# A decoder layer on eight cores: first norm's vector spread by TensorE, pooled sums by a scan, other PSUM banks for one group, last blocks normed singly

### What does this kernel compute?

```python
def rms_norm(x, g):
    y = xf * lax.rsqrt(jnp.mean(xf * xf, axis=-1, keepdims=True) + EPS)
    return (y * g.astype(jnp.float32)).astype(x.dtype)

POOL_WINDOWS = (2, 4, 8, 16)             # trailing mean-pool windows, one per channel group

def pool_mixer(u, pool_w, pool_scale):
    cs = cumulative sum of uf over the tokens
    for gi, w in enumerate(POOL_WINDOWS):          # 128 channels each
        outs.append((c[:, 1:] - prev) / cnt - uf[..., sl])   # trailing mean minus token
    mixed = jnp.einsum('bsgc,gcd->bsgd', pooled, pool_w)
    return mixed.reshape(B, S, POOL_WIDTH) * pool_scale

xn = rms_norm(h, norm_mix_g)
proj = xn @ w_in                                   # u_pool | q | k | v
h = h + concat([pool_mixer(u_pool), dilated_mixture_attention(q, k, v)]) @ w_out
hn = rms_norm(h, norm_ffn_g)
h = h + (silu(hn @ w_gate) * (hn @ w_up)) @ w_down
gate = sigmoid(rms_norm(h, norm_ple_g) @ w_ple_gate)
h = h + gate * (p @ w_ple_proj)
return rms_norm(h, final_norm_g)
```

### What does the change do?

- First norm: instead of 1 MB of the norm's vector, already repeated for 128 partitions, one row of 8 KB is loaded ahead of the first block of x. TensorE spreads it by four float32 matmuls of a column of ones against 512 columns each, and ScalarE copies the four banks to SBUF.
- The pooled products of group c = 1 (the third in order) take banks 3, 4 and 5 in turn instead of the common ring of three.
- The windowed sums of c = 3 and c = 2 are made by one running-sum scan of 512 tokens (add the new token, subtract the one that leaves), with a small sum for its start, instead of 4 or 3 adds; c = 1 and 0 keep their adds. The planned times of `PY` and `M` follow.
- Each eviction into `uT` is one instruction of 512 columns instead of four of 128.
- The attention items of the last head of the second group and of all heads of the third start 4.3 us later in the next stretch, in the plan's time.
- End: block 6 of the second half is normed by itself during block 7's products, with a table load before its root and one after; block 7 squares its first 1,536 columns before the last sum and only 512 after it, has its table loaded before that, and is multiplied and stored in two halves.

```diff
--- before.py
+++ after.py
@@ -163,7 +163,8 @@
         at(a, "NB", key[0], key[1])
         at(a2 - 2.0, "NBS", key[0], key[1])
         for i in range(0, 16, 2):
-            items(a2 + 1.0 + (b2 - a2) * i / 16, [(key[0], key[1], i), (key[0], key[1], i + 1)])
+            first = 1.0 if key[0] == 1 and key[1] < 3 else 5.3
+            items(a2 + first + (b2 - a2 - first + 1.0) * i / 16, [(key[0], key[1], i), (key[0], key[1], i + 1)])
     last_items = seg[-1][2]
     start = t
     for c in (3, 2, 1, 0):
@@ -171,9 +172,10 @@
         for r in range(4):
             t = fill(t, FILL, "U", c, r)
         for n in range(4):
-            tp = t + 1.3 + n * (0.75 * (c + 2))
+            took = 0.75 * (c + 2) if c < 2 else 2.2
+            tp = t + 1.3 + n * took
             at(tp, "PY", c, n)
-            tm = tp + 0.75 * (c + 2) + 0.6
+            tm = tp + took + 0.6
             at(tm, "M", c, n)
             at(tm + 0.4, "E", ("M", c, n))
             if n == 3:
@@ -301,6 +303,17 @@
             at(T + FILL + 0.05, "E", ("LG", t, b, s))
             T += FILL
             T = fill(T, FILL / 8, "LP", t, b, s)
+        if (t, b) == (1, 6):
+            for n, step in enumerate((("HS", t, "Y", b), ("TBL", EXPSET), ("HR", t, "Y", b), ("TBL", SIGSET))):
+                at(T + 2.0 + 0.1 * n, *step)
+            at(T + 3.9, "HM", t, "Y", b)
+            at(T + 6.5, "YS", t, b)
+            continue
+        if (t, b) == (1, 7):
+            for n, step in enumerate((("TBL", EXPSET), ("HA", t, b), ("HS", t, "Y", b), ("HR", t, "Y", b), ("HM", t, "Y", b),
+                                      ("YS", t, b))):
+                at(T + 0.1 + n, *step)
+            continue
         at(T + 2.0, "HS", t, "Y", b)
         if b % 2 == 1:
             at(T + 4.2, "TBL", EXPSET)
@@ -418,12 +431,15 @@
 
 
 def place_psum():
-    ring_a = ring_h = ring_m = ring_t = 0
+    ring_a = ring_h = ring_m = ring_t = ring_p = 0
     item_n = 0
     held = []
     for s in ORDER:
         k = s[0]
-        if k in ("V2", "K2", "Q2", "V", "K", "Q", "U", "UH", "M"):
+        if k == "M" and s[1] == 1:
+            where = (3 + ring_p % 3, 0, 512)
+            ring_p += 1
+        elif k in ("V2", "K2", "Q2", "V", "K", "Q", "U", "UH", "M"):
             where = (ring_a % 3, 0, 512)
             ring_a += 1
         elif k == "TR":
@@ -548,6 +564,8 @@
         fdif, fexp = ([small(f"{n}{i}", [128, 12], F32) for i in range(2)] for n in ("fdif", "fexp"))
         fwgt, *ffac = (small(n, [128, 12], F32) for n in ("fwgt", "ffac0", "ffac1"))
         t16 = small("t16", [128, 16], F32)
+        ybias = small("ybias", [128, 1], F32)
+        usum = small("usum", [128, 1], F32)
         XA = 2 * K1 + 320
         TAIL = XA + 64 * K1
         RING = TAIL + 16 * K1
@@ -573,6 +591,8 @@
         H = sb("H", [128, KC, 256], BF16, R + 40 * K1)
         K2 = [sb(f"K2_{i}", [128, 4, 512], BF16, R + 48 * K1 + 4096 * i) for i in range(2)]
         Q2 = sb("Q2", [128, 4, 256], BF16, R + 56 * K1)
+        grow = sb("grow", [1, D], F32, R + 48 * K1)
+        ones = sb("ones", [1, 128], F32, R + 56 * K1)
         V2 = [sb(f"V2_{i}", [128, 4, 512], BF16, R + 58 * K1 + 4096 * i) for i in range(2)]
 
         V1 = sb("V1", [128, 20, 512], BF16, R)
@@ -636,7 +656,8 @@
         consts_in, consts_pool, eps_set = sig("consts_in"), sig("consts_pool"), sig("eps_set")
         xb_in = [sig(f"xb_in{i}") for i in range(3)]
         slot_in = [sig(f"slot_in{i}") for i in range(NSLOT)]
-        gba_in, nba_in, nb_in = sig("gba_in"), sig("nba_in"), [sig(f"nb_in{i}") for i in range(2)]
+        grow_in, ones_set, spread, gba_made = sig("grow_in"), sig("ones_set"), sig("spread"), sig("gba_made")
+        nba_in, nb_in = sig("nba_in"), [sig(f"nb_in{i}") for i in range(2)]
         signed = sig("signed")
         squared, logged, rooted, normed = sig("squared"), sig("logged"), sig("rooted"), sig("normed")
         biased, weighed = sig("biased"), sig("weighed")
@@ -736,6 +757,11 @@
 
 
         def tensor_program():
+            pe.wait_ge(ones_set, 0)
+            pe.wait_ge(grow_in, 0)
+            for i, bank in enumerate((5, 6, 7, 2)):
+                nc.tensor.matmul(banks[bank][:, 0:512], ones[:], grow[:, i * 512:(i + 1) * 512], start=True, stop=True
+                                 ).then_inc(spread.sem, spread.tick(i))
             pe.wait_ge(consts_pool, "identb")
 
             def project(step, lhs, rhs, n, out=None, last=True):
@@ -1132,9 +1158,7 @@
                 free_uT(eng, c)
                 eng.wait_ge(filled, s)
                 view = uT[c % 2][:, 16:2064].rearrange("p (n m l b r) -> p r b l m n", n=4, m=4, l=8, b=4, r=4)
-                for b in range(4):
-                    inst = put(view[:, r, b], src[:, b * 128:(b + 1) * 128].rearrange("p (l m n) -> p l m n", l=8, m=4))
-                inst.then_inc(done.sem, done.tick(s))
+                put(view[:, r], src.rearrange("p (b l m n) -> p b l m n", b=4, l=8, m=4)).then_inc(done.sem, done.tick(s))
             elif k == "M":
                 _, c, n = s
                 eng.wait_ge(filled, s)
@@ -1201,6 +1225,9 @@
 
         def scalar_program():
             act.wait_ge(eps_set, 0)
+            for i, bank in enumerate((5, 6, 7, 2)):
+                act.wait_ge(spread, i)
+                nc.scalar.copy(gba[:, i * 512:(i + 1) * 512], banks[bank][:, 0:512]).then_inc(gba_made.sem, gba_made.tick(i))
             for s in ORDER:
                 k = s[0]
                 if k == "TBL":
@@ -1225,12 +1252,30 @@
                         else:
                             act.wait_ge(h_added, ("L", t, b, s_))
                     junk_free(t, w, b)
-                    nc.scalar.activation(xnb[b % 2][:], h[:, b, :], AF.Square, accum_out=sums[:, col:col + 1]
+                    lo = 0
+                    if s[1:] == (1, "Y", 7):
+                        lo = 1536
+                        act.wait_ge(squared, (t, w, b, "most"))
+                    nc.scalar.activation(xnb[b % 2][:, lo:D], h[:, b, lo:D], AF.Square, accum_out=sums[:, col:col + 1]
                                          ).then_inc(squared.sem, squared.tick(s[1:]))
+                elif k == "HA":
+                    _, t, b = s
+                    for s_ in range(3):
+                        act.wait_ge(h_added, ("L", t, b, s_))
+                    act.wait_ge(rooted, (t, "Y", b - 3))
+                    nc.scalar.activation(xnb[b % 2][:, 0:1536], h[:, b, 0:1536], AF.Square, accum_out=sums[:, 4:5]
+                                         ).then_inc(squared.sem, squared.tick((t, "Y", b, "most")))
+                    act.wait_ge(squared, (t, "Y", b, "most"))
+                    nc.scalar.activation(ybias[:], sums[:, 4:5], AF.Identity, bias=epst[:], scale=1.0 / D
+                                         ).then_inc(logged.sem, logged.tick((t, "Y", b, "most")))
                 elif k in ("RS", "HR"):
                     key, col = norm_key(s)
                     act.wait_ge(squared, key)
-                    nc.scalar.activation(lns[:, col:col + 1], sums[:, col:col + 1], AF.Ln, bias=epst[:], scale=1.0 / D
+                    rest = epst
+                    if key == (1, "Y", 7):
+                        act.wait_ge(logged, key + ("most",))
+                        rest = ybias
+                    nc.scalar.activation(lns[:, col:col + 1], sums[:, col:col + 1], AF.Ln, bias=rest[:], scale=1.0 / D
                                          ).then_inc(logged.sem, logged.tick(key))
                     act.wait_ge(logged, key)
                     if k == "RS" and key >= 4:
@@ -1579,13 +1624,14 @@
             nc.vector.tensor_tensor(out=out, in0=x, in1=y, op=how).then_inc(h_summed.sem, h_summed.tick((t, op)))
 
         def vector_program():
+            nc.vector.memset(ones[:], 1.0).then_inc(ones_set.sem, ones_set.tick(0))
             nc.vector.memset(epst[:], EPS).then_inc(eps_set.sem, eps_set.tick(0))
             for s in ORDER:
                 k = s[0]
                 if k == "NM":
                     z = s[1]
                     dve.wait_ge(rooted, z)
-                    dve.wait_ge(gba_in, 0)
+                    dve.wait_ge(gba_made, 3)
                     nc.vector.scalar_tensor_tensor(out=xn[z % 2][:], in0=xb[z % 3][:], scalar=rss[:, z % 4:z % 4 + 1],
                                                    in1=gba[:], op0=ALU.mult, op1=ALU.mult
                                                    ).then_inc(normed.sem, normed.tick(z))
@@ -1647,7 +1693,19 @@
                         no = pool_no(c, n) - 1
                         dve.wait_ge(pooled_done, (3 - no // 4, no % 4))
                     cur, off = u, lo
-                    for stp in range(c + 1):
+                    if c >= 2:
+                        if n == 0:
+                            nc.vector.tensor_reduce(out=usum[:], in_=u[:, 16 - w:16], axis=mybir.AxisListType.X, op=ALU.add
```

(33 more changed lines are left out.)

### What does the profiler show before the change?

One profiled execution on the slowest core, in us unless ns is written; L12 is line 12 of the kernel. 1 busy time (PEld: TensorE's weight loads), 2 busy tenths in 40 slices (PEclk: granted clock), 3 DMA queues, 4 the chain that ended last, 5 costly groups with the idle time before them and its releaser, 6 DMA issues.

```text
span 3047.8 us, 43433 instructions; the slowest of 8 cores (3032.2 to 3047.8 us)
## 1 busy us (share of the span) xinstructions
PE 2956.0 (97%) x17984; PEld 1692.9 (56%) x17984; DVE 1609.0 (53%) x2755; ACT 959.1 (31%) x1908; POOL 199.4 (7%) x378
## 2 busy tenths in 40 slices
PE   4999999999979999999999999999999999999998
PEld 3777755565434447548448444444475475484443
DVE  2454312213552667657567553726666576575545
ACT  3555313323431521221221242505212212212424
POOL 1000000000000000000000100000000000001000
PEclk9999999999999999999999999999999999999999
DMA  9333332222263454554553746793444535546452
GB/s 216 115 105 119 67 70 43 43 51 47 45 171 69 77 89 74 95 92 80 90 89 74 122 82 111 204 210 56 85 84 89 92 70 98 92 82 111 90 97 111
DMA packets 105109, 290.20 MB, mean 95 GB/s; under 512 B 35792, under 2 KB 39504, under 8 KB 97872
## 3 DMA queue, kind: packets, MB, share of 16 engines
q0 software_dynamic: 54368, 196.27, 37.4%
q1 hardware_dynamic: 44016, 83.61, 8.6%
q10 hardware_dynamic: 6528, 7.54, 0.9%
HBM read 459.31 MB, written 24.31 MB: 159 GB/s over the span
## 4 chain that ended last, share of the span: by engine, by line
PE 65%; DVE 3%; ACT 3%; DMA 2%; issue 1%; POOL 0%; ACTq 0%; DVEq 0%
PE bank L968 33%; PE bank L765 15%; PE bank L1006 12%; PE bank L746 3%; DMA ring<-wd 1%; ACT xnb L1228 1%; PE bank L903 1%; PE bank L1029 1%; ACT hn L1171 1%; DMA recf<-rec_d 0%; DVE ff L1443 0%; PE bank L895 0%; DVE h L1462 0%; DVE h L1464 0%; DVE recf L1713 0%
## 5 line engine op out<-in xcount | busy, mean ns | idle before, releaser
L765 PE MATMUL bank<-ring,hn 128*128 128x512 bf16 x2048 | 458.7, 381 | 3.3 <-ACT hn L1162 1.9
L746 PE MATMUL bank<-xa,ring 128*128 128x512 bf16 (+1 forms) x2304 | 408.5, 334 | 5.5 <-ACT uT L1136 3.8
L765 PEld LDWEIGHTS bank<-ring,hn 128*128 128x128 bf16 x2048 | 200.3, 98 | 243.2 <-issue 6.2
L968 PE MATMUL bank<-A,ring 128*128 128x512 bf16 x1344 | 317.5, 379 | 0.0
L746 PEld LDWEIGHTS bank<-xa,ring 128*128 128x128 bf16 x2304 | 223.0, 98 | 157.6 <-issue 6.7
L968 PE MATMUL bank<-hn,ring 128*128 128x512 bf16 x1344 | 303.8, 379 | 0.0
L968 PEld LDWEIGHTS bank<-hn,ring 128*128 128x128 bf16 x1344 | 131.5, 98 | 158.6
L968 PEld LDWEIGHTS bank<-A,ring 128*128 128x128 bf16 x1344 | 131.5, 98 | 158.6
L765 PE MATMUL bank<-ring,xa 128*128 128x512 bf16 x768 | 172.4, 379 | 0.9 <-DVE xa L1063 0.9
L1228 ACT ACTIVATE xnb<-h 128x2048 bf16<-128x2048 f32 x48 | 91.7, 1911 | 244.5 <-DVE h L1745 133.2
L968 PE MATMUL bank<-hn,w3q 128*128 128x512 bf16 x672 | 158.8, 379 | 0.0
(11 more groups left out here) (154 smaller groups left out, 4144.6 us busy)
## 6 DMA issues: line engine op xcount, KB each, us to landing
ring<-wg POOLq DMA_DIRECT2D x88, 512.0 KB, 6.6
ring<-wu POOLq DMA_DIRECT2D x88, 512.0 KB, 6.5
ring<-wd POOLq DMA_DIRECT2D x88, 512.0 KB, 6.7
xb<-xs SPq DMA_DIRECT2D x32, 1024.0 KB, 4.9
ring<-wi POOLq DMA_DIRECT2D x40, 512.0 KB, 14.0
ring<-wo POOLq DMA_DIRECT2D x32, 512.0 KB, 10.2
h<-xs SPq DMA_DIRECT2D x64, 256.0 KB, 8.4
ring<-wl POOLq DMA_DIRECT2D x32, 512.0 KB, 12.1
```

Of the source, the lines that this page charges most:

```text
L746: inst = nc.tensor.matmul(dst, lhs(k), rhs(k), start=(k == 0), stop=(k == KC - 1))
L765: inst = nc.tensor.matmul(dst, lhs(k), slots_n[SLOT[c]][:, kk, :], start=(n == 0 and kk == 0 and not begun), stop=(n == len(cs) - 1 and kk ...
L968: inst = nc.tensor.matmul(psum(s), w_[:, kk, :], a_[:, kk, :], start=(m in (4, 3) and kk == 0), stop=(m not in (4, 3) and kk == 7), skip_g ...
```

### What were the times without the change?

| | before |
|---|---|
| median time of 3 runs | 3047.27 us |
| lowest run | 3042.12 us |
| profiled execution, its own time | 3049.57 us |
| span of the profiled core (the slowest of 8) | 3047.8 us |
| spans of the eight cores | 3032.2 to 3047.8 us |
| PE busy | 2956.0 us (97%) |
| DVE busy | 1609.0 us (53%) |
| ACT busy | 959.1 us (31%) |
| POOL busy | 199.4 us (7%) |
| granted TensorE clock, eight cores | 0.993 to 0.996 |
| PE busy in the first of 40 slices | 4 tenths |
| transfers in the first of 40 slices | 216 GB/s |
| PE busy in the pooling stretch (slices 11 and 12) | 9 and 7 tenths |
| PE busy in the last slice | 8 tenths |

### What did the forecast say?

The prediction took TensorE, busy for 97% of the span, as the bound, so only some 90 us of idle time could move. Start -3, pooling stretch -9 and end -2.5 sum to -14.5 us: 3047 to about 3033 us, range 3022 to 3044.

### Did it help?

About level: a run takes 0.46% less time than it did.

The changed kernel took 3034.76 us (median of 7 runs, against 3047.27 us before, run beside it). The ratio is 0.9954, with a 95% interval of 0.9933 to 0.9975: 14 us less by the ratio, clear of noise and far inside 2%. The two medians are 12.5 us apart; they count the executions in which one or both dies ran at a lower granted clock too (two of the seven before, one of the seven after), and the ratio leaves those out.

A forecast was written before the change was run, and what follows sets the result against it.

The forecast's parts named there:

- Start: Start of the kernel: one megabyte less to load is worth up to 4.9 us, taken as -3 us.
- The side remark: Start of the kernel: spreading matmuls and copies may make the first norm about 1 us later; that block waits 17 us anyway.
- Banks: Pooling stretch: third group's products leave the ring of three banks, so the 3.8 us wait for an evicted uT should go.
- Running sums: Pooling stretch: one scan replaces four adds of 0.7 us; with later attention items it takes most of 2.8 us behind probT.
- Later attention items: Pooling stretch: together with the scan, they should take most of the 2.8 us behind probT; no size of their own.
- the same term: Pooling stretch: bank wait, scan, attention items, uT copies, waits behind pooled and smaller waits, together -9 us.
- One-piece copies that free ScalarE: Pooling stretch: the one-piece uT copies free ScalarE; no size of their own.
- A third of the 7.5 us behind pooled: Pooling stretch: only a third of the 7.5 us of waits behind pooled comes back, as the last two groups keep adds.
- End: After the last matmul: table load and block 6's norm leave the chain, square and last store shrink; net -2.5 us.
- The bank term: Pooling stretch: the 3.8 us wait for an evicted uT should go, counted within the stretch's -9 us.

### Why was the prediction right in its sum and wrong in several terms?

The forecast was 3033 us (3022 to 3044), and 3034.76 us was measured. The mean core lost 13 us: 14.3 us in three places (2.8 at the start, 7.9 in the pooling stretch, 3.6 at the end), less some 1.3 us by which the rest grew. The largest is the pooling stretch, the four groups from the first halo matmuls to the last projection, 87.6 to 79.7 us; its main cause is the bank rule for the third group's products. With that rule alone undone in the changed kernel, the stretch grew by 6.5 us and the time was 3040.89 us, a ratio of 0.9973 to the kernel before instead of 0.9954; with it alone put into the kernel before, the stretch shrank by 6.5 us. The 7.9 us are a sum that closes: banks -6.5 us; later attention items, with the one-piece copies and the new start and end, -4.0 us; scans -1.0 us; the new planned times of sums and products +3.6 us.

- **Start, forecast -3 us from one megabyte less to load: right, -2.8 us.** The second block's transposes came at 30.7 instead of 33.5 us, and at 34.0 us with start and end put back together. The side remark that the first norm would be about 1 us later was too small: 2.5 us, as four float32 matmuls took 7.16 us in all, ScalarE's copies followed them bank by bank, and ScalarE loaded a table for the copy and another for the norm, 1.28 us each. It cost nothing, since TensorE then still waited 12.28 us for the second block.
- **Banks, forecast as a wait of 3.8 us that goes: the mechanism was right, the term was mis-sized.** It was worth 6.5 us. The row of the longest wait is not its whole price. The projection behind it ran 5.21 instead of 3.62 us, 1.6 us more. The granted clock in that projection was 0.68 (866 to 871 us), a mean between TensorE's two levels, 1.2 and 2.4 GHz, after PE had stood still for 3.81 us; in the stretches on either side it was 1.00. Ahead of it PE had waited another 1.5 us for the same ring; with the banks alone changed it waited 1.0 us there for the pooled tile instead, so that most of this one was not gained. Wait and slow projection make 5.4 of the 6.5 us, smaller waits of the same stretch the rest.
- **Running sums, forecast with the later attention items to take most of 2.8 us of waits behind probT (the attention probabilities, turned by TensorE, that VectorE copies): wrong.** These waits went (0.2 us left), but not by the scan: they were 0.2 us as well with the adds and their old times put back into the changed kernel, where the attention items stayed late. And the c = 2 stretch became 3.4 us longer. The scan did shorten the sums (2.0 us for a scan and the last step where four adds and the last step took 3.6 us), and at the old planned times this was worth 1.0 us. The new planned times, which I had passed over as bookkeeping, cost 3.6 us: with the times of before and the scans kept, the four groups took 76.1 us instead of 79.7 us. They set two products between two projections, and with three banks in turn the next projection then gets the bank just filled. It is the very wait that the bank rule had removed from c = 0, made anew in c = 2 (2.74 us, and a projection of 5.17 us at a granted clock of 0.68). The new times cost 5.6 us in c = 2 and gave 2.0 us back in c = 1 and c = 0.
- **Later attention items, lumped into the same term: right in sign, for a wait that it did not name as well.** With their old times alone put back, the four groups took 82.4 us, 2.7 us more. The largest piece is a wait that the forecast passed over: 2.2 us right behind the first halo matmuls of c = 3, with a projection of 5.2 us instead of 3.6 us behind it; that stretch took 20.5 instead of 16.5 us, and c = 2 was 1.8 us shorter.
- **One-piece copies that free ScalarE: wrong.** Four pieces took 1.05 us and one piece 1.04 us, so ScalarE was freed of nothing. The four took 0.43 us each by themselves and had overlapped already.
- **A third of the 7.5 us behind pooled (the windowed means, before their product) back: wrong.** These waits are 7.9 us after, on the core looked at. 6.5 us of them stand before the products of c = 0, as all 7.5 us did; 1.0 us went, and 1.4 us came up before a product of c = 1 that had waited for its bank. The products of c = 0 wait for VectorE's adds for c = 0 and the factors in between, which the change left. The output projection stretch became 1.1 us longer by the mean; which of its waits that is, I did not isolate.
- **End, forecast -2.5 us: right in kind, -3.6 us measured.** I charged 3 us for block 6's table loads and norm inside block 7. They did delay the last sum, but by 1.6 us: between last matmul and last sum it is 3.3 instead of 1.7 us on every core. VectorE's norm of block 6 stood before both of block 7's sums, and three quarters of it ran while TensorE still worked, where I had it between them. What left the chain after the last sum is 5.3 us in the mean of the cores (12.7 to 7.5 us): no table load, a short square, one norm instead of two, half a store.
- **The bank term was 2.7 us too small, the scan and its times 2.6 us the wrong way, the end 1.1 us too small:** the errors cancelled, so the sum was better than its terms, and that was luck. With start and end put back together the kernel took 3042.51 us, 7 us more than the full change by the ratios, close to the 6.4 us that the two stretches show.

ScalarE's table load of 1.28 us agrees with the Trainium skill, "ScalarE: Activation LUTs", What ACT_TABLE_LOAD costs, which measured about 1283 ns for every set. In this trace nothing came on top of it: the load at 3015.43 us ended at 3016.71 us, and ScalarE's next instruction began at 3016.72 us.

### What carries over to other kernels?

When TensorE takes PSUM banks in turn, count the steps between two long steps: if their number plus one is the number of banks, the next long step waits for the one just ended, however early its data are. A side step with its own banks, or one side step between two long ones, removes that. A wait of TensorE can cost more than its own length. Behind waits of 3.81, 2.74 and 2.16 us here a projection of 16 matmuls took 5.2 to 6.3 us instead of 3.6 us; behind waits of 1.69 and 1.76 us it took 3.63 us; and once it took 5.09 us behind three waits of 0.4 to 1.0 us. What decides between these was not tried. And a list of planned times is to be read as code, since it decides the order of steps and through it the banks.

### What did the runs show of the hardware?

A scan over 512 float32 elements takes nearly twice an add over about as many (1.28 against 0.71 us). It is far shorter than three or four adds, and by these rows only 0.14 us shorter than two; the groups with one and two adds kept them, so that was not tried. From the changed kernel and the kernel before:

```profile
793.62 1.28 DVE L1703 TENSOR_TENSOR_SCAN Tp<-uT,usum 128x512 f32<-128x512 f32 x1
```

```profile
807.00 0.71 DVE L1653 TENSOR_TENSOR Tp<-uT 128x526 f32<-128x526 f32 x1 [1.68 <-ACT uT L1136]
```

The Trainium skill, "DVE: opcode table, instruction layouts, handler registers and perf-mode slots", Datapath and trigger behaviour, says that the built-in scan program runs at half throughput; the two rows, a factor of 1.8 apart, come near that.

Copies of 512 float32 columns from a bank to SBUF took 0.58 us into a contiguous row (the spread vector) and 1.04 us into the interleaved layout of uT, in one piece or in four:

```profile
9.71 0.58 ACT L1230 COPY gba<-bank 128x512 f32<-128x512 f32 x1 [1.12 <-PE bank L763]
...
779.33 1.04 ACT L1161 COPY uT<-bank 128x512 f32<-128x512 f32 x1
```

```profile
792.07 1.05 ACT L1136 COPY uT<-bank 128x128 f32<-128x128 f32 x4 [3.67 <-PE bank L746]
```

What of the layout makes the difference was not tried.
